# A streaming encoder layer: first loads and splits of the two MLP stages moved to the end of the stage ahead of each

### What does this kernel compute?

```python
x = x + cross_attn(rmsnorm(x, g_xattn), mk, mv, w_q, w_o)
hm = rmsnorm(x, g_mlp)
x = x + jnp.square(jax.nn.relu(hm @ w_up)) @ w_down      # w_up 1024 x 4096, w_down 4096 x 1024
...
y_prompt, y_sample = rmsnorm(x, g_final)
```

### What was edited?

A region `Ahead` of 12288 float32 columns is allocated around the last three stages. In `attended_projection` it holds the raw w_o; once that is split, SyncE loads into it the four first pieces of w_up (tiles 10, 11, 14 and 15) and the first two of the seven operands of the first group (tiles 12 and 13); ScalarE and VectorE split the first weights ahead of the last tile. In `mlp_up` those loads and splits are left out; near its end SyncE loads the first hidden unit and four pieces of w_down, and the unit and the first piece are split after the last weight split. `mlp_down` leaves out these in turn. In `attended_projection` the operand halves of tile t-2 now stand ahead of the square and the norm of tile t, and their store ahead of the store of x. The weights and operands of the later steps lie in tiles of other shapes, with the same contents.

```diff
+class Ahead:
+    COLUMNS = 12288
+    def __init__(self, nc, outer, base):
+        at = lambda name, column, shape, dt: nc.alloc_sbuf_tensor_at("ahead_" + name, [P, *shape], dt, offset=base + 4 * column)
+        self.source = at("source", 0, [KD, D], F32)
+        raw, first = [at(f"up_raw{e}", 8192 * e, [2, 4, 256], F32) for e in range(2)], at("up_first", 10240, [2, 2, 512], F32R)
+        ops = at("up_ops", 2048, [2, 6, 2, 256], F32R)
...
+        raw, halves = at("down_raw", 2048, [4, D], F32), at("down_w", 8192, [2, D], F32R)
+        a_halves = at("down_a_halves", 0, [2, 4, 2, P], F32R)
+        self.down_a = at("down_a", 6144, [4, 2, P], F32)[:]
...
 attended_projection, sync:
+                def load_up_weights(x, e):
+                    sp.wait_ge(wlo_ok, KD)
+                    sp.dma_start(ahead.up_raw[x][e], up_weights(io)[x, e]).then_inc(ahead.up_raw_in[x][e], 16)
+                def load_up_operands(i):
+                    for j in range(2):
+                        sp.wait_ge(h_st[j], 16 * 3)
+                    src = scr["h2"][0:6].rearrange("t p l i c -> p t l i c")
+                    for l in range(2):
+                        sp.dma_start(ahead.up_ops[i][:, :, l].bitcast(F32), src[:, :, l, i]).then_inc(ahead.up_ops_in[i], 16)
                 for t in range(TILES):
                     if t + 2 < TILES:
                         load_source(t + 2)
+                    if t >= 2:
+                        store_operands(t - 2)
                     store_x(t)
                     if t + 2 < TILES:
                         load_x(t + 2)
-                    if t >= 2:
-                        store_operands(t - 2)
+                    if 10 <= t < 12:
+                        load_up_weights(t % 2, 0)
+                    if 12 <= t < 14:
+                        load_up_operands(t % 2)
+                    if 14 <= t < 16:
+                        load_up_weights(t % 2, 1)
 attended_projection, scalar (vector in the same way, with the low halves):
+                    if t >= 2:
+                        operand_halves(t - 2)
+                    if t == LAST:
+                        for x2 in range(2):
+                            act.wait_ge(ahead.up_raw_in[x2][0], 16)
+                            nc.scalar.activation(ahead.up_first[x2][0].rearrange("p (k f) -> p k f", k=4), ahead.up_raw[x2][0][:, :, 0:P],
+                                                 ACT.Copy).then_inc(ahead.up_whi, 1)
                     square(t)
                     if t >= 1:
                         take_normed(t - 1)
-                    if t >= 2:
-                        operand_halves(t - 2)
 mlp_up, sync:
-                load_weights(0, 0, 0)
-                load_operands(0, 0)
-                load_weights(0, 1, 0)
-                load_weights(0, 0, 1)
-                load_weights(0, 1, 1)
-                for i in range(1, 7):
+                for i in range(2, 7):
                     load_operands(0, i)
...
+                sp.wait_ge(mm, product(LAST, 1, 1))
+                sp.dma_start(ahead.down_raw[0], down_weights(io)[0, 0]).then_inc(ahead.down_raw_in[0], 16)
+                for x in range(2):
+                    sp.wait_ge(a_st[x], 16)
+                sp.dma_start(ahead.down_a.rearrange("p f h n -> p (f h) n"),
+                             scr["a"][0].rearrange("p f h n -> p (f h) n")[:, :, 0:P]).then_inc(ahead.down_a_in, 16)
+                for f in range(1, 4):
+                    sp.dma_start(ahead.down_raw[f], down_weights(io)[0, f]).then_inc(ahead.down_raw_in[f], 16)
                 for x in range(2):
                     store_hidden(LAST, x)
 mlp_up, scalar (vector in the same way, with the low halves):
                     for i in range(7):
                         for x in range(2):
                             step(q, i, x)
+                    if q == LAST:
+                        act.wait_ge(wlo_ok, split(LAST, 6, 1))
+                        act.wait_ge(ahead.down_a_in, 16)
+                        nc.scalar.activation(ahead.down_a_halves[0], ahead.down_a, ACT.Copy).then_inc(ahead.down_ahi, 1)
+                        act.wait_ge(ahead.down_raw_in[0], 16)
+                        nc.scalar.activation(ahead.down_w_halves[0], ahead.down_raw[0], ACT.Copy).then_inc(ahead.down_whi, 1)
                 squared(LAST, 6, 1)
 mlp_up, vector:
-                for x in range(2):
-                    weight_half(0, 0, x)
                 dve.wait_ge(*operands_stored)
 mlp_down, sync (scalar and vector start from f = 1 in the same way):
-                load_hidden(units[0])
-                for f in range(FT):
-                    load_weights(0, f)
                 load_rows(units[0])
```

More of the change, by code:

```diff
@@ L1995, in _, with up_weights, down_weights, attended_projection @@
                         stream_outputs(s.streams, s.streams_n)
-def attended_projection(nc, outer, io, scr):
+class Ahead:
+    COLUMNS = 12288
+    def __init__(self, nc, outer, base):
+        sem = lambda n: outer.new("ah_" + n)
+        at = lambda name, column, shape, dt: nc.alloc_sbuf_tensor_at("ahead_" + name, [P, *shape], dt, offset=base + 4 * column)
+        self.source = at("source", 0, [KD, D], F32)
+        raw, first = [at(f"up_raw{e}", 8192 * e, [2, 4, 256], F32) for e in range(2)], at("up_first", 10240, [2, 2, 512], F32R)
+        ops = at("up_ops", 2048, [2, 6, 2, 256], F32R)
+        self.up_raw = [[raw[e][:, x] for e in range(2)] for x in range(2)]
+        self.up_ops = [ops[:, i] for i in range(2)]
+        self.up_first = [[first[:, x, l] for l in range(2)] for x in range(2)]
+        self.up_raw_in = [[sem(f"up_raw{x}{e}") for e in range(2)] for x in range(2)]
+        self.up_ops_in = [sem(f"up_ops{i}") for i in range(7)]
+        self.up_whi, self.up_wlo = sem("up_whi"), sem("up_wlo")
+        raw, halves = at("down_raw", 2048, [4, D], F32), at("down_w", 8192, [2, D], F32R)
+        a_halves = at("down_a_halves", 0, [2, 4, 2, P], F32R)
+        self.down_raw = [raw[:, f] for f in range(4)]
+        self.down_a = at("down_a", 6144, [4, 2, P], F32)[:]
+        self.down_w_halves, self.down_a_halves = ([t[:, l] for l in range(2)] for t in (halves, a_halves))
+        self.down_raw_in, self.down_a_in = [sem(f"down_raw{f}") for f in range(4)], sem("down_a")
+        self.down_whi, self.down_wlo, self.down_ahi, self.down_alo = (sem("down_" + n) for n in ("whi", "wlo", "ahi", "alo"))
+def up_weights(io):
+    return io["w_up"][0].rearrange("(e k p) (m f) -> m e p k f", e=2, p=P, f=256)
+def down_weights(io):
+    return io["w_down"][0].rearrange("(c f p) n -> c f p n", f=4, p=P)
+def attended_projection(nc, outer, io, scr, ahead):
     sem = lambda n: outer.new("s8_" + n)
@@ L2008, in attended_projection @@
         g = sb("g", [P, D])
-        raw = sb("raw", [P, KD, D])
+        raw = ahead.source
         w_hi, w_lo = sb("w_hi", [P, KD, D], F32R), sb("w_lo", [P, KD, D], F32R)
@@ L2178, in _ @@
                         source_half(t + 1)
+                    if t >= 2:
+                        operand_halves(t - 2)
+                    if t == LAST:
+                        for x2 in range(2):
+                            dve.wait_ge(ahead.up_whi, x2 + 1)
+                            hi, lo = (half.rearrange("p (k f) -> p k f", k=4) for half in ahead.up_first[x2])
+                            nc.vector.tensor_tensor(lo, ahead.up_raw[x2][0][:, :, 0:P], hi.bitcast(F32), ALU.subtract).then_inc(ahead.up_wlo, 1)
                     residual_and_norm(t)
@@ L2218, in attended_projection, with mlp_up @@
     return h_st[0], 16 * ((TILES + 1) // 2)
-def mlp_up(nc, outer, io, scr, operands_stored):
+def mlp_up(nc, outer, io, scr, ahead, operands_stored):
     sem = lambda n: outer.new("s9_" + n)
@@ L2236, in mlp_up @@
         sb, ps = room.sb, room.ps
-        ops = sb("ops", [P, 6, 2, 7, 256], F32R)
-        w_hi, w_lo = sb("w_hi", [P, 2, 7, 512], F32R), sb("w_lo", [P, 2, 7, 512], F32R)
-        raw = sb("raw", [P, 2, 2, 4, 256])
+        later = sb("ops", [P, 5, 6, 2, 256], F32R)
+        ops = [*ahead.up_ops, *(later[:, i] for i in range(5))]
+        w = sb("w", [P, 2, 2, 6, 512], F32R)
+        raw = ahead.up_raw
         s = sb("s", [P, 2, 4, 512])
@@ L2243, in mlp_up @@
         acc = ps("acc", [P, 2, 3, 512])
-        raw_in = [[sem(f"raw_in{x}{e}") for e in range(2)] for x in range(2)]
-        ops_in = [sem(f"ops_in{i}") for i in range(7)]
-        s12_ok, s3_ok, s4_ok, whi_ok, wlo_ok, mm = (sem(n) for n in ("s12", "s3", "s4", "whi", "wlo", "mm"))
+        raw_in, ops_in, whi_ok, wlo_ok = ahead.up_raw_in, ahead.up_ops_in, ahead.up_whi, ahead.up_wlo
+        s12_ok, s3_ok, s4_ok, mm = (sem(n) for n in ("s12", "s3", "s4", "mm"))
         p1_ok, u2_ok, w5_ok, c11_ok, c22_ok, c12_ok, c21_ok = (sem(n) for n in ("p1", "u2", "w5", "c11", "c22", "c12", "c21"))
@@ L2269, in upper @@
         def upper(x, e):
-            return raw[:, x, e, :, 0:P]
+            return raw[x][e][:, :, 0:P]
         def lower(x, e):
```

(85 more changed lines are left out.)

### What does the profiler show before the change?

How to read it: one execution, slowest core, us unless ns; L and a number is a source line. 1 busy time by engine, 2 the same in 40 slices (tenths; PEclk the granted TensorE clock), 3 DMA queues, 4 the chain that set the end, 5 groups by cost and what they waited for, 6 DMA issues and landing times. The chain is left out here.

```text
span 2882.9 us, 36142 instructions
## 1 busy us (share of the span) xinstructions
PE 2660.2 (92%) x14103; PEld 2335.9 (81%) x14103; DVE 1430.6 (50%) x2271; ACT 988.2 (34%) x1812; POOL 91.3 (3%) x197
## 2 busy tenths in 40 slices
PE   7998896999799698799589999999989999999998
PEld 7986564888589687588589999999978888888887
DVE  5873463332311265256466666667744444544444
ACT  4231223332321254334355655556632121221111
POOL 0003000000000000000000000000000000000001
PEclk9999997999899799899799999999999999999999
DMA  5445986343532544467764383474363323623322
GB/s 161 124 140 146 250 206 203 103 140 132 200 106 65 195 148 160 153 241 293 281 221 130 121 284 121 139 244 144 128 233 103 102 89 102 212 84 92 95 81 66
DMA packets 374628, 449.48 MB, mean 156 GB/s; under 512 B 83773, under 2 KB 315517, under 8 KB 371964
## 3 DMA queue, kind: packets, MB, share of 16 engines
q1 hardware_dynamic: 349708, 424.85, 45.9%
q0 software_dynamic: 4736, 13.11, 1.5%
q10 hardware_dynamic: 20016, 9.21, 1.1%
HBM read 295.16 MB, written 151.94 MB: 155 GB/s over the span
## 5 line engine op out<-in xcount | busy, mean ns | idle before, releaser
L81 PE MATMUL s_ps_acc<-s_ops,s_w_hi 128*128 128x384 f32 (+1 forms) x1344 | 440.9, 328 | 38.5 <-DMA s_ops<-scr_h 27.8
L82 PE MATMUL s_ps_acc<-s_ops,s_w_hi 128*128 128x384 f32 (+1 forms) x1344 | 440.2, 328 | 0.0
L83 PE MATMUL s_ps_acc<-s_ops,s_w_lo 128*128 128x384 f32 (+1 forms) x1344 | 440.1, 327 | 0.0
L81 PE MATMUL s_ps_acc<-s_w_hi,s_a_hi 128*128 128x512 f32 x1088 | 424.2, 390 | 13.3 <-DVE s_w_lo L2695 11.3
L82 PE MATMUL s_ps_acc<-s_w_lo,s_a_hi 128*128 128x512 f32 x1088 | 424.0, 390 | 0.0
L83 PE MATMUL s_ps_acc<-s_w_hi,s_a_lo 128*128 128x512 f32 x1088 | 423.9, 390 | 0.0
L2710 DVE TENSOR_TENSOR s_xs<-s_xs,s_ps_acc 128x1024 f32<-128x1024 f32 x136 | 165.9, 1221 | 388.4 <-PE s_ps_acc L83 388.4
L81 PEld LDWEIGHTS s_ps_acc<-s_ops,s_w_hi 128*128 128x128 f32 x1344 | 254.4, 189 | 40.0 <-DMA s_ops<-scr_h 28.6
L82 PEld LDWEIGHTS s_ps_acc<-s_ops,s_w_hi 128*128 128x128 f32 x1344 | 254.4, 189 | 0.0
L83 PEld LDWEIGHTS s_ps_acc<-s_ops,s_w_lo 128*128 128x128 f32 x1344 | 254.2, 189 | 0.0
L81 PEld LDWEIGHTS s_ps_acc<-s_w_hi,s_a_hi 128*128 128x128 f32 x1088 | 204.8, 188 | 56.3 <-issue 13.9
(11 more groups left out here) (347 smaller groups left out, 4483.2 us busy)
## 6 DMA issues: line engine op xcount, KB each, us to landing
s_raw<-in_w_up_dram SPq DMA_DIRECT2D x96, 512.0 KB, 5.0
s_a<-scr_a SPq DMA_DIRECT2D x64, 512.0 KB, 5.0
s_raw<-in_w_down_dram SPq DMA_DIRECT2D x64, 512.0 KB, 3.7
scr_h<-s_hs SPq DMA_DIRECT2D x17, 1792.0 KB, 7.7
scr_a<-s_c SPq DMA_DIRECT2D x32, 768.0 KB, 4.4
s_ops<-scr_h SPq DMA_DIRECT2D x28, 768.0 KB, 10.4
s_x<-in_x_prompt_dram SPq DMA_DIRECT2D x32, 512.0 KB, 4.6
scr_a<-s_c SPq DMA_DIRECT2D x16, 640.0 KB, 3.7
```

Of the source, the lines that this page charges most:

```text
L81: nc.tensor.matmul(out, w_hi, x_hi, start=first, stop=False, skip_group_check=onto)
L82: nc.tensor.matmul(out, w_hi, x_lo, start=False, stop=False, skip_group_check=onto)
L83: return nc.tensor.matmul(out, w_lo, x_hi, start=False, stop=last, skip_group_check=onto)
```

### How fast was the old version?

| what | value |
|---|---|
| time, median of 3 runs | 2883.96 us (2883.71 to 2887.49) |
| profiled execution | 2884.86 us |
| its span | 2882.9 us |
| TensorE matmul (PE) busy | 2660.2 us, 92% of the span |
| VectorE (DVE) busy | 1430.6 us, 50% |
| ScalarE (ACT) busy | 988.2 us, 34% |
| mean DMA rate over the span | 156 GB/s |
| matmuls of the up stage on L81: idle before them | 38.5 us, 27.8 of it ended by the operand loads |
| matmuls of the down stage on L81: idle before them | 13.3 us, 11.3 of it ended by the low half of the first weights |

### What happened to the run time?

Change in run time: -0.69%.

The changed kernel takes 2862.69 us (median of 5 runs, 2861.44 to 2869.59) against 2883.96 us (5 runs, 2881.11 to 2890.68). The ratio is 0.9931, 95% interval 0.9917 to 0.9945: 16 to 24 us faster. The profiled execution took 2861.44 us, its span 2859.4 us.

A forecast was written before the change was run, and what follows sets the result against it. The prediction took TensorE to bound all three stages except at their two joints, where its idle lies on the path to the end. It summed 2884 - 14 (first joint) - 7 (second joint) = 2863 us, range 2855 to 2872.

The forecast's parts named there:

- Idle at the joints is on the path to the end: Both joints: TensorE's idle of 25.03 and 2.82 us, then 11.32 us, delays the end, since later stages keep TensorE busy.
- First up matmul 14.4 us earlier: Projection to up stage: the first up matmul starts near 1420.5 instead of 1434.89 us, still waiting for the last operand store.
- Loads ahead cost nothing in the projection: Projection, tiles 10 to 15: 5.2 MB loaded earlier are charged nothing, as sources are requested nearly two tiles ahead.
- the feared starvation, to 2892 us: Projection: early loads and reordered halves starve TensorE by more than the 21 us gained; slower by over 0.2% got 0.03.
- The second product pair waits for the last operand store: Up stage opening: the 2.82 us wait goes, but the second product waits for that store to land before its sums.
- 14 us booked for the first joint, TensorE being the limit away from the joints: Projection to up stage: 14 us gained in all; TensorE bounds all three stages except at their two joints.
- All engines enter a block together; second entry near 3.8 us after the last up matmul, 7 us gained: Up to down stage: entry near 2122.5 us, after two added ScalarE passes of 1.06 us; 7.4 us gained, 7 booked.

### Why was the prediction right?

The forecast was 2863 us, from 14 us at the first joint (projection to up stage) and 7 us at the second (up stage to down stage); measured were 2862.69 us against 2883.96 us. The main cause is the one it named: loads and splits that TensorE stood waiting for were moved in front of the joint. With the first joint's part alone the kernel took 2865.74 us against 2882.57 us, with the second's alone 2877.96 us. What sets the size of the gain is the transfers taken out of the opening of each stage, that is of the rush of loads at its start. In the up opening 5.24 MB fewer run at 347 GB/s, which makes 15.1 us; the changed trace is 15.9 us ahead at the end of that opening and 15.1 us at the last up matmul. Putting 1.57 MB of them back moved the end of the opening 3.3 us later, although the stage then started 1.8 us earlier; adding 1.57 MB of useless loads to the down opening lengthened its wait from 2.73 to 6.66 us. That forecast and measurement agree within 0.3 us is luck: one term was 1.1 us too small, the other 1.2 us too large, and the five runs of the changed kernel spread over 8 us.

Point by point:

- **Idle at the joints is on the path to the end.** Right. The sum in the traces, counted from the projection's first matmul, is 15.1 + 5.8 = 20.9 us.
- **First up matmul 14.4 us earlier.** 13.0 us. The last part of the projection got shorter as argued: with the new order alone the idle fell from 25.03 to 22.59 us. But the last tile began 2.0 us late.
- **Loads ahead cost nothing in the projection.** This is the step that was wrong in size. Sources are requested nearly two tiles ahead, yet the 1.57 MB of the second operand stood in the queue just in front of the last tile's source, and VectorE had to split that source before it could finish tile 15. TensorE itself lost only 0.31 us there, so the feared starvation, to 2892 us, stayed away.
- **The second product pair waits for the last operand store.** Right: 3.40 us of idle behind sums that the landing of that store released.
- **14 us booked for the first joint, TensorE being the limit away from the joints.** 15.1 us. It came out near because the smaller gain at the start was made up behind it: the wait inside chunk 0, ended by the next chunk's weights at the end of the same queue, shrank from 7.79 to 4.42 us. The forecast counted when the first products can start. It did not see that the kernel before had this 7.79 us wait inside the stage, nor that a queue at 346 GB/s sets the end of the opening. The new order (2.4 us) and the late last tile (2.0 us) nearly cancel, which leaves the bytes.
- **All engines enter a block together; second entry near 3.8 us after the last up matmul, 7 us gained.** TensorE entered after 3.59 us and the first down matmul gained 7.7 us (forecast 7.4, where its own rows give 7.5). 1.9 us of that were lost inside the stage: the wait for the sum into the rows came out at 2.73 instead of 1.98 us, and 14 instead of 9 matmuls ran at the slow rate after the joint. So 5.8 us are left, close to 2.62 MB at 367 GB/s, 7.1 us, less the 1.1 us by which the halves made ahead delay the block's end (GpSimd's first instruction 3.40 instead of 2.33 us after the last up matmul). Other traces of the down stage differ by 1 us or more without a change to it, so this agreement is no closer than that.

### What carries over to other kernels?

When a stage opens with more loads than the engines can hide, ask how many bytes have to pass before the load that ends the last wait of the rush: here the bytes taken out of the queue ahead of it, divided by the rate in that stretch, gave the gain, and the idle before the first matmul alone did not tell it. Look for the next wait of the same queue, tens of matmuls later, before booking the gain of an earlier start. What is loaded ahead must not stand in the queue in front of a load that the running stage needs next; here 1.57 MB in the wrong place took back 2.0 to 4.3 us in three traces of the same projection.

### What did the hardware show?

- **Rate of a full queue.** With a mean DMA share of 1.05 to 1.09, the up opening ran at 344 to 347 GB/s (weights and operands in pieces of 1 KB) and the down opening at 367 to 374 GB/s (rows of 4 KB, hidden rows in pieces of 512 B). The Trainium skill ("DMA: Bandwidth & Descriptors", section Specifications) gives about 358 GB/s as the HBM limit of a core, half of a stack's 716 GB/s. The traces, with one core at work, lie on both sides of it, and the measurement decides.
- **Cost of a restart.** The first 8 us of a run of matmuls in the down stage of the kernel after, first after the joint, then after the wait for the sum into the rows. The columns are the stretch, its length, busy us (and starts) of PE, PEld, DVE, ACT and POOL, granted clock, DMA share, GB/s:
```profile
2104.63:2112.63 8.00, 8.00 (x23) 6.32 (x24) 3.50 (x3) 2.83 (x4) 0.00 (x0) 0.62 1.05 345
2132.23:2140.23 8.00, 8.00 (x35) 6.65 (x36) 4.57 (x4) 4.02 (x4) 0.00 (x0) 1.00 0.92 282
```
  and after the same wait in the kernel with 1.57 MB of useless loads in the down opening:
```profile
2132.51:2140.51 8.00, 8.00 (x25) 6.41 (x26) 3.34 (x3) 4.01 (x4) 0.00 (x0) 0.68 0.92 285
```
  After 2.73 us of idle 35 matmuls start in 8 us at clock 1.00; after 6.66 us it is 25 at 0.68, part of the time at 1.2 GHz. That is 10 matmuls of 0.23 us, 2.3 us, and so most of the 2.4 us by which the useless loads cost more than the later end of the wait. The length of the idle does not settle it alone: 2.82 us in the up stage of the kernel before was followed by slow matmuls (0.69 us for the first), 3.40 us in the kernel after by fast ones (0.41 us). After 3.59 us the down stage began slowly in the kernel after (0.77 us) and fast in the kernel with the second joint's part alone (0.47 us).
- **Spread from untouched code.** The projection's first matmul fell anywhere within 10.2 us over seven profiled executions, and within 6.1 us over the four of them on one chip, although nothing ahead of it differs. Medians of a few runs do not part theories that differ by 4 us here; positions counted from a common matmul do so better. They too move without a change: from its first matmul to the end, the down stage took 752.9, 753.0 and 754.3 us in the three kernels that load nothing ahead for it.
